# Two row-block stages whose last two units run chunk by chunk, and a norm whose inverse is spread without diagonals

## What was changed

- `last_rows`: in both row-block stages the last two units are taken together, chunk by chunk: for each of the 8 chunks first the second-last unit's three products, then the last unit's. Each bank closes after two chunks of both units. The four halves are needed in this order: the first of the one, the first of the other, the second of the one, the second of the other. `half_used` keeps its count of four.
- ACT: of the next stage's halves one fewer is cast ahead of the squares, that one stands behind them, and two (`split(1)`) stand behind the root. The last pair of squares becomes two single ones, and the first of these waits for a new signal of VectorE's residual (`x_seventh`).
- `ssq` and the former `ssq_both` (now `ssq_columns` and `inverse_spread`) wait for five signals instead of four. The number of `keep_clock` matmuls behind `down` changes from 5 and 7 to 3 and 6.
- The inverse behind `down`, and x's own, are no longer made into diagonals: VectorE takes only the reciprocal of the columns, and TensorE loads a column, broadcast, as stationary operand and the identity as moving one.

```diff
         rms = sb("rms", [P, T])
-        inv_diag = rms[:, :].rearrange("p (t n) -> p t n", t=NT)
-        x_diag = rinv[:, :].rearrange("p (t n) -> p t n", t=NT)
         pos_i = sb("pos_i", [P, NT], I32)
...
+            def residual_squares(last_bank, n):
+                for k in range(KC // 2 - 1):
+                    square(xT[:, :, :], xn2, 2 * k, 2, (d_drained, last_bank - 2 + k), "sq_ready")
+                square(xT[:, :, :], xn2, KC - 2, 1, (sem("x_seventh"), n), "sq_ready")
+                square(xT[:, :, :], xn2, KC - 1, 1, (d_drained, last_bank + 1), "sq_ready")
             def roots_of(name):
...
-            def norm_modulated(name, sq, shifts, ready=None, split_behind=None):
-                if ready:
-                    squares(xT[:, :, :], sq, ready)
+            def norm_modulated(name, sq, shifts, behind=None, split_behind=None):
                 roots_of(name)
+                if behind:
+                    behind()
                 for j in range(KC):
...
                 split(4)
-            split(1)
+            split_half()
             table_of_roots()
-            squares(xT[:, :, :], xn2, lambda k: (d_drained, D_AT["down"] + k + 1))
-            split(1)
-            next_stage()
-            norm_modulated("ssq_both", xn2, mods[:, 1, 0:KC], split_behind=6)
+            residual_squares(D_AT["down"] + 3, 1)
+            split_half()
+            norm_modulated("ssq_both", xn2, mods[:, 1, 0:KC], lambda: (split(1), next_stage()), split_behind=6)
...
                     split(1)
-            split(6)
-            squares(xT[:, :, :], xn2, lambda k: (d_drained, D_AT["wout2"] + k + 1))
-            split(1)
-            norm_modulated("ssq_ffn", xn2, mods[:, 1, 3 * KC:4 * KC])
+            split(5)
+            split_half()
+            residual_squares(D_AT["wout2"] + 3, 2)
+            split_half()
+            norm_modulated("ssq_ffn", xn2, mods[:, 1, 3 * KC:4 * KC], lambda: split(1))
...
-            def diagonal(dst, root_cols, inverse_cols, signal):
-                own(V.reciprocal(inverse_cols, root_cols))
-                for t in range(NT):
-                    V.tensor_scalar(dst[:, t, :], ident[:, :], inverse_cols[:, t:t + 1], None,
-                                    ALU.mult).then_inc(sem(signal), 1)
             def inverse_root(name):
-                if name != "ssq_both":
-                    inverse = rinv[:, :] if name != "ssq_ssd" else psA[:, A_AT[name] % BANKS, T:2 * T]
-                    dve.wait_ge(*((sem("y_roots"), 1) if name == "ssq_ssd" else (a_drained, A_AT[name] + 1)))
-                    own(V.reciprocal(inverse, rms[:, :]))
-                    return inverse
-                dve.wait_ge(sem("roots"), 1)
-                diagonal(inv_diag, roots[:, 1, :], inverses[:, 1, :], "inv_diag")
-                dve.wait_ge(sem("inv_rows"), 1)
-                return psA[:, A_AT[name] % BANKS, T:2 * T]
+                if name == "ssq_both":
+                    dve.wait_ge(sem("roots"), 1)
+                    V.reciprocal(inverses[:, 1, :], roots[:, 1, :]).then_inc(sem("inverted"), 1)
+                    dve.wait_ge(sem("inv_rows"), 1)
+                    return psA[:, A_AT[name] % BANKS, T:2 * T]
+                inverse = rinv[:, :] if name != "ssq_ssd" else psA[:, A_AT[name] % BANKS, T:2 * T]
+                dve.wait_ge(*((sem("y_roots"), 1) if name == "ssq_ssd" else (a_drained, A_AT[name] + 1)))
+                own(V.reciprocal(inverse, rms[:, :]))
+                return inverse
...
                     b = Dr.bank()
-                    residual(2 * k, b[:, 0:T], gate_col)
+                    ins = residual(2 * k, b[:, 0:T], gate_col)
+                    if k == BANKS - 1:
+                        ins.then_inc(sem("x_seventh"), 1)
                     Dr.free(residual(2 * k + 1, b[:, T:2 * T], gate_col), settle=True)
...
             dve.wait_ge(sem("x_roots"), 1)
-            diagonal(x_diag, roots[:, 0, :], inverses[:, 0, :], "x_diag")
+            V.reciprocal(inverses[:, 0, :], roots[:, 0, :]).then_inc(sem("x_inverse"), 1)
...
-            def inverse_rows(o, diag, signal, n):
+            def inverse_rows(o, c):
                 for t in range(NT):
-                    pe.wait_ge(sem(signal), n + t + 1)
-                    last = mm(o[:, t * P:(t + 1) * P], ones[:, :], diag[:, t, :], start=True, stop=True)
+                    last = mm(o[:, t * P:(t + 1) * P], inverses[:, c, t:t + 1].broadcast_to([P, P]), ident[:, :],
+                              start=True, stop=True)
                 return last
-            def ssq(src):
-                b = A.bank()
+            def ssq_columns(b, src, weights):
                 for j in range(KC):
-                    if j % 2 == 0:
+                    if j % 2 == 0 or j == KC - 1:
+                        norms.n += 1
+                        pe.wait_ge(sem("sq_ready"), norms.n)
+                    for t in range(NT):
+                        last = mm(b[:, 2 * t:2 * t + 2], src[:, j, t * P:(t + 1) * P], weights(j),
+                                  start=j == 0 and t == 0, stop=j == KC - 1, skip_group_check=True)
+                A.full(last)
+            def ssq(b, src):
+                for j in range(KC):
+                    if j % 2 == 0 or j == KC - 1:
                         norms.n += 1
                         pe.wait_ge(sem("sq_ready"), norms.n)
                     last = mm(b[:, 0:T], ones[:, :], src[:, j, :], start=j == 0, stop=j == KC - 1)
                 A.full(last)
-            def ssq_both(src, weights, between):
-                b = A.bank()
-                for j in range(KC):
-                    if j % 2 == 0:
-                        norms.n += 1
-                        pe.wait_ge(sem("sq_ready"), norms.n)
-                    for t in range(NT):
-                        last = mm(b[:, 2 * t:2 * t + 2], src[:, j, t * P:(t + 1) * P], weights[:, j, :],
-                                  start=j == 0 and t == 0, stop=j == KC - 1, skip_group_check=True)
-                A.full(last)
-                between()
-                inverse_rows(b[:, T:2 * T], inv_diag, "inv_diag", 0).then_inc(sem("inv_rows"), 1)
+            def inverse_spread(b, c, n):
+                pe.wait_ge(sem("inverted"), n)
+                inverse_rows(b[:, T:2 * T], c).then_inc(sem("inv_rows"), 1)
...
+            def last_rows(banks, rhs, at):
+                n = halves.n
+                halves.n += 4
+                for j in range(KC):
+                    for u in range(2):
+                        h = n + 2 * u + j // 4
+                        s = h % SLOTS * HALF + j % 4 * P
+                        if j % 4 == 0:
+                            pe.wait_ge(lo_ready, h + 1)
+                        w = [part_[:, s:s + P] for part_ in (w_hi, w_lo)]
+                        m = [part_[:, at + u, :] for part_ in rhs]
+                        o = banks[j // 2][:, (j % 2) * T:(j % 2 + 1) * T]
+                        first = mm(o, w[0], m[0], start=False, stop=False, skip_group_check=True)
+                        second = mm(o, w[0], m[1], start=False, stop=False, skip_group_check=True)
+                        third = mm(o, w[1], m[0], start=False, stop=u == 1, skip_group_check=True)
+                        if u == 0 and j % 4 == 0:
+                            first.then_inc(half_used, 1)
+                        if u == 1 and j == KC - 1:
+                            first.then_inc(half_used, 1)
+                            second.then_inc(half_used, 1)
+                    if j % 2 == 1:
+                        Dr.full(third)
             def row_blocks(n, rhs, ready, in_second=None):
...
                 one(1, between=in_second)
-                turns, rest = divmod(n - 3, 4)
+                turns, rest = divmod(n - 4, 4)
                 with repeat(pe, turns, {halves: 8}) as i:
                     for j in range(4):
                         one(i * 4 + (j + 2))
                 for j in range(rest):
                     one(turns * 4 + 2 + j)
-                one(n - 1, last=True)
+                pe.wait_ge(*ready(n - 1))
+                last_rows(banks, rhs, n - 2)
                 stage_ends()
...
             first_banks = [Dr.bank(), Dr.bank()]
-            ssq_both(xn2, both_w, lambda: keep_clock(first_banks[0], 5))
-            keep_clock(first_banks[0], 7)
+            b = A.bank()
+            ssq_columns(b, xn2, lambda j: both_w[:, j, :])
+            keep_clock(first_banks[0], 3)
+            inverse_spread(b, 1, 1)
+            keep_clock(first_banks[0], 6)
...
                 elif j == KC - 1:
-                    A.full(inverse_rows(A.bank(), x_diag, "x_diag", 0))
+                    pe.wait_ge(sem("x_inverse"), 1)
+                    A.full(inverse_rows(A.bank(), 0))
                 ssd_pair(j)
...
             row_blocks(MIXC, (mix_hi, mix_lo), lambda k: (sem("mix_lo"), k + 1), ssq_heads)
-            ssq(xn2)
+            b = A.bank()
```

(5 more changed lines are left out.)

## What the kernel has to compute

```python
# end of the first block
f = silu(h @ w_gate) * (h @ w_up)                 # 256 x 2816
x = x + g2 * (f @ w_down)                         # "down": 22 row blocks of w_down
x = rms_norm(x, normf_g)                          # closing norm of the first block
# second block
h = rms_norm(x, norm_mix) * (1 + scale_m) + shift_m
proj = h @ w_in                                   # "dt", "win2"
y = concat(pool_mixer(...), ssd_mixer(...)) @ w_out   # "wout2": 12 row blocks of w_out
x = x + gate_m * y
h = rms_norm(x, norm_ffn) * (1 + scale_f) + shift_f
q = h @ w_query                                   # "query", then the experts
```

## The kernel as it stood

| | |
|---|---|
| median of 3 runs | 1389.25 us (1388.26 to 1390.29) |
| the profiled execution | 1390.32 us |
| its span, first to last instruction | 1388.5 us |
| TensorE busy | 1362.2 us, 98% of the span |
| mean granted TensorE clock | 0.996 of full speed |

### Its profile

The page is one execution under the profiler, slowest core; times in us unless marked ns, Lnnn a source line. Parts: engine busy times, 40 slices in busy tenths (PEclk is TensorE's granted clock), DMA queues, the critical chain, the costliest instruction groups (busy, mean ns, idle before and its releaser), DMA issues.

```text
span 1388.5 us, 32152 instructions
## 1 busy us (share of the span) xinstructions
PE 1362.2 (98%) x9840; PEld 1267.2 (91%) x9840; DVE 1037.2 (75%) x2233; ACT 887.4 (64%) x1861; POOL 653.5 (47%) x503
## 2 busy tenths in 40 slices
PE   7999999999999999999999999999999999999998
PEld 4798999999999989999999999999998888888886
DVE  6778867888988496439999868888876666666665
ACT  5668765555446665547888687777765555555554
POOL 4896783000006868688888887777730000000000
PEclk9999999999999999999999999999999999999998
DMA  9776565988983633565555554444455666566662
GB/s 343 272 253 228 198 244 189 323 320 317 336 331 122 215 127 123 188 216 168 182 182 183 182 168 154 159 156 151 154 166 194 195 192 189 194 196 193 189 194 90
DMA packets 79798, 283.84 MB, mean 204 GB/s; under 512 B 8822, under 2 KB 8950, under 8 KB 79611
## 3 DMA queue, kind: packets, MB, share of 16 engines
q1 hardware_dynamic: 79738, 283.07, 59.7%
HBM read 281.99 MB, written 1.05 MB: 204 GB/s over the span
## 4 chain that ended last, share of the span: by engine, by line
PE 79%; POOL 6%; issue 5%; PEld 3%; DVE 3%; ACT 2%; DMA 1%; PEldq 0%; POOLq 0%; SPq 0%; DVEq 0%
PE psA L1821 19%; PE psA L1825 19%; PE psA L1824 19%; POOL w_lo L563 6%; PE psD L1821 6%; PE psD L1824 5%; PE psD L1825 5%; PE psD L2283 1%; PEld psA L1821 1%; PE psD L2284 1%; PEld psA L1825 1%; PEld psA L1824 1%; DMA xT<-x 1%; DVE arena L1540 1%; PEld psD L2240 0%
## 5 line engine op out<-in xcount | busy, mean ns | idle before, releaser
L628 ACT CAST w_hi<-raw 128x512 fp32r<-128x512 f32 x864 | 529.5, 620 | 424.7 <-PE psA L1821 306.8
L563 POOL TENSOR_TENSOR w_lo<-raw,w_hi 128x512 fp32r<-128x512 f32 x476 | 632.7, 1348 | 353.6 <-ACT w_hi L628 343.1
L1821 PE MATMUL psA<-h_hi,w_hi 128*128 128x256 f32 x1568 | 452.8, 289 | 0.7 <-POOL w_lo L563 0.5
L1824 PE MATMUL psA<-h_lo,w_hi 128*128 128x256 f32 x1568 | 443.0, 283 | 0.0
L1825 PE MATMUL psA<-h_hi,w_lo 128*128 128x256 f32 x1568 | 442.9, 282 | 0.0
L1099 DVE TENSOR_TENSOR w_lo<-raw,w_hi 128x512 fp32r<-128x512 f32 x388 | 266.1, 691 | 152.7 <-ACT w_hi L628 151.6
L1821 PEld LDWEIGHTS psA<-h_hi,w_hi 128*128 128x128 f32 x1568 | 300.0, 191 | 4.3 <-issue 1.5
L1824 PEld LDWEIGHTS psA<-h_lo,w_hi 128*128 128x128 f32 x1568 | 300.2, 191 | 0.1
L1825 PEld LDWEIGHTS psA<-h_hi,w_lo 128*128 128x128 f32 x1568 | 299.9, 191 | 0.0
L1821 PE MATMUL psA<-w_hi,u_hi 128*128 128x512 f32 x512 | 199.4, 389 | 0.4 <-DVE u_lo L1162 0.4
L1825 PE MATMUL psA<-w_hi,u_lo 128*128 128x512 f32 x512 | 199.2, 389 | 0.0
(11 more groups left out here) (391 smaller groups left out, 2212.5 us busy)
## 6 DMA issues: line engine op xcount, KB each, us to landing
raw<-expert_down SPq DMA_DIRECT2D x128, 512.0 KB, 3.2
raw<-expert_up SPq DMA_DIRECT2D x128, 512.0 KB, 4.2
arena<-ada SPq DMA_DIRECT2D x96, 512.0 KB, 5.3
raw<-gateup SPq DMA_DIRECT2D x44, 512.0 KB, 5.4
raw<-feat SPq DMA_DIRECT2D x28, 512.0 KB, 3.8
raw<-win SPq DMA_DIRECT2D x24, 512.0 KB, 3.3
raw<-down SPq DMA_DIRECT2D x22, 512.0 KB, 6.1
raw<-wout SPq DMA_DIRECT2D x20, 512.0 KB, 3.2
```

Of the source, the lines that this page charges most:

```text
L563: nc.gpsimd.tensor_tensor(w_lo[:, s * HALF:(s + 1) * HALF], raw_half(n), w_hi[:, s * HALF:(s + 1) * HALF].bitcast(F32), ALU.subtract).then ...
L628: nc.scalar.copy(w_hi[:, n % SLOTS * HALF:(n % SLOTS + 1) * HALF], raw_half(n)).then_inc(hi_ready, 1)
L1821: first = mm(o, w[0], m[0], start=start, stop=False, skip_group_check=True)
L1824: mm(o, w[0], m[1], start=False, stop=False, skip_group_check=True)
```

## Measured

About level: a run takes 0.14% more time than it did.

The changed kernel takes 1392.42 us, median of 22 runs (1390.51 to 1394.88), beside 1390.26 of 22 runs of the kernel before (1388.26 to 1393.32). The ratio is 1.0014, with a 95% interval of 1.0008 to 1.0020: about 1.9 us more, between 1.1 and 2.8, inside the 0.2% that the prediction put down as no change.

A forecast was written before the change was run, and what follows sets the result against it. TensorE, busy 98% of the span, was taken as the bound, pacing the sums at both seams. +0.95 + 0.05 + 1.0 + 0.26 - 0.60 = +1.66 us on 1389.25 gave 1390.9 us, range 1388.3 to 1393.0.

The forecast's parts named there:

- H2 late in wout2: End of wout2: TensorE waits for GpSimd to lower the last unit's first half, now wanted after three products; +0.95 us.
- Split squares and the extra semaphore: Both seams: single squares and the added signal fit under the 3.7 us of sums; 0.
- H2 in down: End of down: the last unit's first half, lowered by VectorE, is finished just before it is wanted; +0.05 us.
- Earlier banks: Both seams: banks closed sooner gain 0, because the sums still start behind the last product and need 3.7 us.
- The first norm instruction of wout2 under H7's lowering: Behind wout2: GpSimd lowering the next stage's fourth half holds VectorE's first norm instruction; +1.0 us.
- h_lo 0 in down: Down's norm: VectorE's first h_lo instruction is held by GpSimd's lowering of the next stage's fourth half; +0.26 us.
- No diagonals: Behind down: without the two diagonal multiplications, TensorE spreads the inverse sooner; -0.60 us.
- the clock stayed at 1.00 at the wout2 product: Contradicts the rival that the longer pause lowers the clock there, 1.1 us more, 1392.0 us; chance 0.14.
- both waits appeared: Contradicts the rival that neither wout2's late half nor the lowering under the norm costs time, 1388.6 us; chance 0.12.
- the tail was not on the path: Contradicts the rival that earlier squares bring the sums forward at both seams, 1387.5 us; chance 0.05.
- the low clock as the same before and after: Behind down: clock taken as 0.50 from 425 to 428 us in both kernels.

The follow-up runs named there:

- e2: Changed kernel with wout2's last two units multiplied one after the other again; ratio to the kernel before 1.0005.
- e5: Changed kernel with wout2's last two units taken two chunks at a time, six products each; ratio to the kernel before 1.0000.
- e6: Changed kernel with wout2's last two units taken four chunks at a time, twelve products each; ratio to the kernel before 0.9992.
- e7: Kernel before with half of the sums of squares behind wout2 left out; ratio to the kernel before 0.9995.
- e8: Changed kernel with half of the sums of squares behind wout2 left out; ratio to the kernel before 0.9993.
- e1: Changed kernel with the two casts behind wout2 put ahead of the root again; ratio to the kernel before 1.0002.
- e12: e11 plus wout2's norm in the down stage's form: sums in columns, inverse spread by TensorE; ratio to the kernel before 0.9970.
- e3: Kernel before with only the inverse spread without diagonals and the changed number of keep-alive matmuls; ratio to the kernel before 0.9996.
- e9: Kernel before with the diagonal-free spread, a later cast in down's norm, and 128 instead of 2 moving columns in down's sums; ratio 0.9977.
- e10: As e9, but with 32 moving columns in down's sums instead of 128; ratio to the kernel before 0.9992.
- e11: e9 with 128 moving columns also in the final norm's sums; ratio to the kernel before 0.9977.

## Review

### Why the prediction was right

It gave +1.66 us and 1390.9 on the scale of the three runs shown; the seams gave +1.55, the runs +1.9 (1.1 to 2.8). The median of 1392.42 lies 1.5 above that 1390.9 mainly because the kernel before took 1390.26 over 22 runs, 1.0 more than over the three. The parts were right one by one. That their sum meets the seams to 0.1 us is partly luck: where the clock fell moved the down seam between 22.90 and 24.54 us in six profiles with the same code there.

- *H2 late in wout2, +0.95:* 0.94, the part that e2 gives back. The product due at 554.73 starts at 555.57 (0.84) and is 0.10 slower than usual. e2, e5 and e6 pin it to GpSimd's lowering.
- *Split squares and the extra semaphore, 0:* in wout2 0.08. H0 to the sums' start grew by 1.02 in all, and the gap ahead of the sums is 0.37 us instead of 0.29, in e2 and e6 too.
- *H2 in down, +0.05:* 0.06 in these two profiles (H0 to sums 6.21 against 6.15), but not shown: the old order there took 6.15 to 6.32 over eight profiles, the new one 6.19 to 6.34 over six.
- *Earlier banks, 0:* shown by e2, where they are taken away, and by e7 and e8, where TensorE's cover is cut in half.
- *The first norm instruction of wout2 under H7's lowering, +1.0:* 0.98, given back by e1. The Trainium skill, SBUF — State Buffer, section "Who interferes with whom", says that a VectorE instruction with two SBUF inputs contends with a GpSimd instruction that reads SBUF, and that the one that issues later is blocked whole. The trace agrees: the instruction with xT and rinv in SBUF started 0.08 us behind GpSimd's and took 1.47 us beside it; down's norm instructions, with the inverse in PSUM, took 0.47 to 0.48 beside it. (e12's in wout2, with the inverse in PSUM, took 0.48 too, but GpSimd was done by its start.)
- *h_lo 0 in down, +0.26:* 0.24.
- *No diagonals, -0.60:* 0.65 less from root to norm, in the changed kernel (2.65 to 2.00) and in e3 alone. At the end of the seam the changed kernel is 0.44 ahead, e3 0.76: of the 0.32 between them h_lo 0 is 0.24. The prediction has TensorE stop once behind down, at the last h_lo; it stops again at the 61st product (0.54 us before, 0.44 in the changed kernel and 0.45 in e3), which took nothing off the gain.
- *The rivals:* the clock stayed at 1.00 at the wout2 product in the profile, and the 22 runs' mean clock, 0.994 to 0.997, is what the kernel before has beside the experiments; both waits appeared; the tail was not on the path.

What it did not see is that the kernel's own scatter of 1 to 2 us has a share in these seams: the place of the granted clock's fall. The prediction took the low clock as the same before and after the earlier trace rows; in down it was nearly so in these two profiles, but in the final norm it was not. In the changed kernel's profile the last spread took 1.38 us, 2.08 before. With the 0.55 us ahead of the down seam, that is why its span is only 0.2 us longer. In the unchanged code of the final norm the last fall moves from profile to profile, so nothing ties it to the change.

Part of why the fall moves against the sums can be read: in nine of the ten profiles in which it fell near down it came 399.4 us behind the clock's first rise, which lies 22.5 to 25.4 us into the span, and in e1 a little later. In those profiles, then, its place in the sums went by when the clock had first risen and when the sums began. Left open: why that rise moves, and the scatter ahead of the down seam, where at H0 e1 was 3.2 us late and e7 2.1 early in unchanged code.

### What to carry to other kernels

Reordering the end of an accumulation so that results come out earlier pays only if the next engine is waiting for them; check first whether its own work has gaps, and count anew when each operand is wanted, because the second of two interleaved operands is wanted at once. Work moved off one engine's path (two casts behind a root) moves what it triggers on another, so look at what runs beside that. Where the effect is below a run's scatter, time the segment between two instructions that both kernels have, and repeat a suspected wait at several distances. A trace is one execution: before you call two kernels alike by it, compare the mean granted clock of all their runs, which told e9 from e10 and e9 from e11.

### What the hardware showed that was not expected

- The granted clock fell from 1.00 to 0.50 during 32 matmuls of two moving columns, with TensorE busy 1.00 of the time, in four profiles of ten, and up to 0.7 us behind their end in the other six. With 128 columns it fell there in none of three profiles, with 32 not in the one profile taken, though most of that kernel's runs had a lower clock. With two columns the sums took 3.70 to 5.28 us by where the fall lay; with 128 they took 3.81 each time.
- Two more the prediction had counted on. A pause of 1.46 us on TensorE, ahead of the wout2 product, left the clock at 1.00. And a reciprocal of 128x256, with one input in SBUF, was not held by GpSimd (1.75 us beside its lowerings in the changed kernel and before), while the norm instruction behind it, with two, was held by the second of those lowerings.
